# All eight input-projection panels of the second pass from seven half-size products

## The diff under test

In the second pass the eight a and u panels are made from seven products of 8 matmuls each. x is multiplied by its token factor while it is taken from the staging tiles (`norm_x`, VectorE) in place of ScalarE's unnormed copy, so the results need no factor. The sums of activation blocks (`in_sum`) and of weight blocks (`in_weights`) are new VectorE work. The order of the panels changes, both pooling tiles of a group are made on GpSimd once its panel is closed, and the first half panel of v's weights goes to a place of its own, loaded ahead. The squares of the next tokens are taken while the first pass computes attention values times probabilities and its first gate panel; the factors are broadcast at the start of the last down projection instead of near its end.

```diff
+SPLIT_IN = [("a", 0), ("a", 1), ("a", 2), ("u", 0), ("a", 3), ("u", 1), ("u", 2), ("u", 3)]
+POOL_END_AFTER = {("a", 1): 0, ("a", 2): 1, ("a", 3): 2, ("u", 2): 3}
+SPLIT_POOLED = {("a", 2): 0, ("u", 0): 1, ("u", 1): 2}
+
+
+def in_order(p):
+
+    return SPLIT_IN if p == 1 else IN_ORDER
...
-        out += [("wv", vp, kh) for vp, kh in V_PARTS[p]]
-        for stg in IN_ORDER:
+        out += [("wv", vp, kh) for vp, kh in V_PARTS[p] if not v_aside(p, vp, kh)]
+        for stg in in_order(p):
             out.append(("w" + stg[0], stg[1]))
...
+        aext_b = [hx0[:, 2 * T:2 * T + 4 * LX].bitcast(F32).rearrange("p (a n) -> p a n", a=2),
+                  xring[:, :, :].rearrange("p c n -> p (c n)")[:, 0:2 * LX].rearrange("p (a n) -> p a n", a=2)]
...
+        IN = {1: hx[:, 1, :, :], 2: room[0][:, 8 * T:12 * T].bitcast(BF16).rearrange("p (c n) -> p c n", c=HALF),
+              3: H11, 4: H22, 5: room[0][:, 12 * T:16 * T].bitcast(BF16).rearrange("p (c n) -> p c n", c=HALF),
+              6: H21, 7: H12}
+        in_y = [g[:] for g in sgt]
...
+            for n in range(32, 64):
+                stage(n)
             sp.wait_ge(*summed.at("panel", SLOT_OF["down", LAST - 1, 7][0]))
-            for n in range(32, 96):
+            for n in range(64, 76):
                 stage(n)
-            for t in range(2):
-                for i in range(8):
-                    store_y(0, t, i)
+            for i in range(8):
+                store_y(0, 0, i)
+                stage(76 + i)
+            for n in range(84, 96):
+                stage(n)
+            for i in range(8):
+                store_y(0, 1, i)
             for n in range(96, 128):
...
-                gp.wait_ge(*dve_out.at("a", 1, t, 2 * g))
-                gp.wait_ge(*dve_out.at("a", 1, t, 2 * g + 1))
+                gp.wait_ge(*act_out.at("crossed", 1, "wa", g, t == 0))
+                gp.wait_ge(*dve_out.at("made", 1, "wa", g, t))
...
+                    if j == SLOT_OF["down", LAST, 3][0]:
+                        gp.wait_ge(*summed.at("panel", SLOT_OF["up", 21][0]))
+                        gp.dma_start(out=wx_panel, in_=w_v[0, 0, :, :, :].rearrange("p k n -> p (k n)")
+                                     ).then_inc(*v_aside_land.tick())
+                        add_squares_until(0, OUT_ADDS[0] + 32 + 6)
+                        gp.dma_start(out=wsT, in_=wsT_d.rearrange("p (h t) -> p h t", h=8)).then_inc(*C_WST.tick(1))
+                        gp.dma_start(out=bbc, in_=bbc_d.rearrange("p (h t) -> p h t", h=8)).then_inc(*C_BBC.tick(1))
+                        gp.dma_start(out=poolw, in_=pool_w.rearrange("g (ic p) d -> p g ic d", p=128)
+                                     ).then_inc(*C_POOLW.tick(1))
                     continue
...
                 if j >= NSLOT and PANELS[BEFORE[j]][0] == "wa" and SLOT_OF[PANELS[BEFORE[j]]][1] == BEFORE[j]:
-                    pool_tile(PANELS[BEFORE[j]][1], 1)
+                    for t in range(2):
+                        pool_tile(PANELS[BEFORE[j]][1], t)
...
-                        if p == 1 and (t, vp, kh) == (0, 0, 0):
+                        if p == 1 and (t, vp, kh) == (0, 1, 1):
+                            banks.release("stat", "fin", 0, 0)
                             stat("fin", 0, 1)
...
+                def in_product(n, what, m):
+
+                    _, j = panel(p, *what)
+                    r = BANK_OF[m]
+                    if m in (1, 2, 5):
+                        bank("made", p, *what, r)
+                    if n == 0 and m not in (3, 4):
+                        pe.wait_ge(*in_sums.at(m))
+                    if m not in (2, 5):
+                        pe.wait_ge(*in_prepared.at(n, m))
+                    if m == 4:
+                        pe.wait_ge(*act_out.at("second", p, *what))
+                    if m == 3:
+                        pe.wait_ge(*dve_out.at("second_fifth", p, *what))
+                    if m in (7, 6):
+                        pe.wait_ge(*(act_out if what[0] == "wa" else dve_out).at("crossed", p, *what, m == 6))
+                    w = stationary(what, m, j, n)
+                    for k in range(HALF):
+                        mm = pe.matmul(ps[:, banks.bank["made", p, *what, r], :], lhsT=w[:, k, :],
+                                       rhs=moving(what, m, k), start=(m in (1, 2, 5) and k == 0),
+                                       stop=(k == HALF - 1 and m in (7, 6, 1)), skip_group_check=True)
+                    mm.then_inc(*summed.tick("product", p, *what, m))
+
+                for n, (name, g) in enumerate(in_order(p)):
...
+                    if p == 1:
+                        for m in PRODUCTS:
+                            in_product(n, ("w" + name, g), m)
+                            if (name, g, m) == ("u", 3, 1):
+                                pool_mm(p, 3)
+                        close(j)
+                        if (name, g) in SPLIT_POOLED:
+                            if SPLIT_POOLED[name, g] == 0:
+                                pe.wait_ge(*C_POOLW.at(p))
+                            pool_mm(p, SPLIT_POOLED[name, g])
+                        continue
...
-                        if p == 0 and nn == 24:
+                        if p == 0 and nn == 0:
...
-            def staged_to_h(n):
-                _, _, t, c = STAGED[n]
+            def square_of_token(n):
+                _, _, b, c = STAGED[n]
                 act.wait_ge(*xst_land[n % 4].at(n))
-                to_h("mix", G_MIX, 1, t, c, xst[n % 4])
+                act.activation(out=xst[n % 4], in_=xst[n % 4], func=AF.Square,
+                               accum_out=tokss[:, b, c:c + 1]).then_inc(*squared.tick("tok", b, c))
...
+                def in_split(n, name, g):
+
+                    what = ("w" + name, g)
+                    act.wait_ge(*summed.at("product", p, *what, 2))
+                    if n >= 2:
+                        before, gb = SPLIT_IN[n - 2]
+                        act.wait_ge(*dve_out.at("made", p, "w" + before, gb, 1))
+                    else:
+                        act.wait_ge(*squared.at("v", 1, 1, 7))
+                    act.activation(out=in_y[n % 2], in_=psum("made", p, *what, 0), func=AF.Copy
+                                   ).then_inc(*act_out.tick("second", p, *what))
+                    if name == "u":
+                        return
+                    if g == 0:
+                        act.wait_ge(*dve_out.at("y", 0, 1, KC - 1))
+                        act.wait_ge(*x_normed.at(1, KC - 1))
+                    elif g == 1:
+                        for i in range(8):
+                            act.wait_ge(*y_stored[1][i].at(0))
+                    for t in (1, 0):
+                        if g >= 2:
+                            act.wait_ge(*pool_step.at("pbf", p, g - 2, t))
+                        act.wait_ge(*summed.at("product", p, *what, 4 if t else 3))
+                        act.activation(out=aext_of(g, t)[:, 1 - t, HALO:LX], in_=psum("made", p, *what, 1 - t), func=AF.Copy
+                                       ).then_inc(*act_out.tick("crossed", p, *what, t == 0))
...
+                        if p == 0 and 8 <= nth < 24:
+                            square_of_token(32 + nth - 8)
...
+                                for i in range(4 if p == 0 else 0):
+                                    square_of_token(48 + 4 * (2 * t + cc) + i)
...
+            def norm_x(t, c):
+
+                n = STAGE_NO["scl", 1, t, c]
+                dve.wait_ge(*xst_land[n % 4].at(n))
+                dve.wait_ge(*act_out.at("stat", "mix", 1, t))
+                dve.scalar_tensor_tensor(out=hT[:, t, c, :], in0=xst[n % 4], scalar=gv[:, G_MIX + c:G_MIX + c + 1],
+                                         in1=rmix[t][:], op0=ALU.mult, op1=ALU.mult).then_inc(*x_normed.tick(t, c))
...
+                def in_sum(in0, in1, op, m):
+                    dve.tensor_tensor(out=IN[m].rearrange("p c n -> p (c n)"), in0=in0.rearrange("p c n -> p (c n)"),
+                                      in1=in1.rearrange("p c n -> p (c n)"), op=op).then_inc(*in_sums.tick(m))
+
+                def in_weights(n, m):
+
+                    name, g = SPLIT_IN[n]
+                    what = ("w" + name, g)
+                    j = SLOT_OF[what][p]
+                    b11, b12, b21, b22 = blocks(what, j)
+                    extra = wx[:, n % 2, :, :, :]
+                    if m == 7:
+                        dve.wait_ge(*w_land[SLOT[j]].at(j))
+                        if n >= 2:
+                            before, gb = SPLIT_IN[n - 2]
+                            dve.wait_ge(*summed.at("panel", SLOT_OF["w" + before, gb][p]))
+                        else:
+                            dve.wait_ge(*summed.at("v_half", p, 0))
+                        ins = dve.tensor_tensor(out=extra[:, 2], in0=b21, in1=b22, op=ALU.add)
+                    elif m == 4:
+                        ins = dve.tensor_tensor(out=b21, in0=b21, in1=b11, op=ALU.subtract)
```

(143 more changed lines are left out.)

138 lines of the change are left out of this document (60 added, 78 removed).

## The program it belongs to

```python
h = rmsnorm(x, norm_mix_g)
proj = h @ w_in                                   # (B, S, 3072): a 1024 | u 1024 | v 1024
y_pool = multiscale_pool(proj[..., :1024], pool_w, pool_scale)   # trailing means over 2/4/8/16 positions
y_sgu = spatial_gating(proj[..., 1024:], sgu_norm_g, w_spatial, b_spatial)   # u * (W_s rmsnorm(v) + b)
x = x + concatenate([y_pool, y_sgu], -1) @ w_out
x = x + memory_cross_attention(rmsnorm(x), rmsnorm(mem), w_q, w_k, w_v, w_o)
x = x + (silu(rmsnorm(x) @ w_gate) * (rmsnorm(x) @ w_up)) @ w_down
return rmsnorm(x, final_norm_g)
```

## Where the time went without the edit

| | |
|---|---|
| median of 3 runs | 2619.64 us |
| fastest run | 2618.26 us |
| the profiled execution | 2616.2 us |
| its span (slowest core) | 2614.7 us |
| PE busy | 2572.5 us (98%) |
| DVE busy | 1609.9 us (62%) |
| ACT busy | 590.1 us (23%) |
| POOL busy | 386.3 us (15%) |
| PE in the chain that ended last | 90% of the span |
| granted PE clock in the 40 slices of the span | 0.9 or more in each |

### One profiled run, no edit

The page is one execution under the profiler, slowest core; times in us unless marked ns, Lnnn a source line. Parts: engine busy times, 40 slices in busy tenths (PEclk is TensorE's granted clock), DMA queues, the critical chain, the costliest instruction groups (busy, mean ns, idle before and its releaser), DMA issues.

```text
span 2614.7 us, 38441 instructions; the slowest of 8 cores (2604.3 to 2614.7 us)
## 1 busy us (share of the span) xinstructions
PE 2572.5 (98%) x12654; PEld 1223.0 (47%) x12654; DVE 1609.9 (62%) x2521; ACT 590.1 (23%) x1143; POOL 386.3 (15%) x451
## 2 busy tenths in 40 slices
PE   9999999999999999999999999999999999999997
PEld 4566545544444444444444444444444444444443
DVE  4644243366686677677643358547677668668655
ACT  4400234431101101111363104542111110110113
POOL 2000000140000000000051334232000000000015
PEclk9999999999999999999999999999999999999999
DMA  9899988735354445545879437215446445544643
GB/s 237 140 147 169 194 196 192 184 65 97 70 97 91 86 76 99 95 73 113 185 181 254 86 70 173 95 57 98 91 73 104 82 77 93 91 87 74 105 89 129
DMA packets 67965, 308.39 MB, mean 118 GB/s; under 512 B 7488, under 2 KB 9664, under 8 KB 46272
## 3 DMA queue, kind: packets, MB, share of 16 engines
q0 software_dynamic: 41424, 243.84, 51.4%
q1 hardware_dynamic: 26352, 62.09, 7.4%
HBM read 494.68 MB, written 26.74 MB: 199 GB/s over the span
## 4 chain that ended last, share of the span: by engine, by line
PE 90%; DMA 6%; DVE 2%; issue 1%; POOL 0%; ACT 0%; DVEq 0%; ACTq 0%; SPq 0%; POOLq 0%
PE ps L1192 55%; PE ps L933 14%; PE ps L1143 4%; PE ps L1243 4%; PE ps L1064 3%; PE ps L1116 3%; PE ps L966 2%; DMA xst<-x 2%; DMA xT<-x 2%; PE ps L883 2%; DMA vwo_s<-xst 1%; PE ps L899 1%; DVE hT L1919 1%; DVE hx L1583 1%; DMA hx<-w_o 1%
## 5 line engine op out<-in xcount | busy, mean ns | idle before, releaser
L1192 PE MATMUL ps<-hT,wsl 128*128 128x512 bf16 x1344 | 317.5, 379 | 0.0
L1192 PE MATMUL ps<-hx,wsl 128*128 128x512 bf16 x1344 | 303.8, 379 | 0.0
L1192 PE MATMUL ps<-hT,wx 128*128 128x512 bf16 x1344 | 303.8, 379 | 0.0
L933 PE MATMUL ps<-hT,wsl 128*128 128x512 bf16 x1280 | 285.2, 382 | 4.0 <-DVE hT L1919 3.8
L1192 PEld LDWEIGHTS ps<-hT,wx 128*128 128x128 bf16 x1344 | 131.5, 98 | 158.6
L1192 PEld LDWEIGHTS ps<-hx,wsl 128*128 128x128 bf16 x1344 | 131.5, 98 | 158.6
L1192 PEld LDWEIGHTS ps<-hT,wsl 128*128 128x128 bf16 x1344 | 131.5, 98 | 158.6
L1192 PE MATMUL ps<-ym,wx 128*128 128x512 bf16 x864 | 203.3, 379 | 0.0
L933 PEld LDWEIGHTS ps<-hT,wsl 128*128 128x128 bf16 x1280 | 125.3, 98 | 158.1 <-issue 14.7
L683 POOL TENSOR_TENSOR hx<-hx 128x512 f32<-128x512 f32 x119 | 153.1, 1287 | 71.9 <-ACT hx L1287 65.9
L1192 PE MATMUL ps<-hx,wx 128*128 128x512 bf16 x672 | 158.7, 379 | 0.0
(11 more groups left out here) (228 smaller groups left out, 3353.6 us busy)
## 6 DMA issues: line engine op xcount, KB each, us to landing
wsl<-w_gate POOLq DMA_DIRECT2D x44, 1024.0 KB, 8.0
wsl<-w_up POOLq DMA_DIRECT2D x44, 1024.0 KB, 7.9
wsl<-w_down POOLq DMA_DIRECT2D x48, 768.0 KB, 6.4
xst<-x SPq DMA_DIRECT2D x96, 256.0 KB, 5.4
wsl<-w_out POOLq DMA_DIRECT2D x16, 1024.0 KB, 10.4
y<-xT SPq DMA_DIRECT2D x32, 512.0 KB, 12.2
xT<-x POOLq DMA_DIRECT2D x16, 512.0 KB, 30.8
wsl<-w_a POOLq DMA_DIRECT2D x8, 1024.0 KB, 14.5
```

Source lines behind the costliest of these rows:

```text
L933: m = pe.matmul(ps[:, b, :], lhsT=w[:, k, cc * 128:(cc + 1) * 128], rhs=src[:, k, :], start=(k == 0), stop=(k == KC - 1))
L1192: mm = pe.matmul(ps[:, banks.bank["made", p, *what, r], :], lhsT=w[:, k, :], rhs=moving(what, m, k), start=(opens and k == 0), stop=(k == ...
```

## A guess before measuring

TensorE was taken to bound the kernel where the change acts: 13.8 us saved plus 5 at the seam less 5 waiting for VectorE, about 14 us less, 2606 us, within 2596 to 2620; 0.98 for within 2%.

## On the chip

The kernel now needs 0.72% more time.

The changed kernel is slower: 2635.2 and 2638.7 us, against 2618.3 to 2619.6 us for the kernel before; the ratio is 1.0072, 95% interval 1.0055 to 1.0089, about 19 us.

What follows compares the result with a forecast made beforehand.

Steps and rivals of the forecast that it cites:

- its wait for VectorE: Before the output projection: TensorE waits for VectorE after the last three panels, all u panels; taken as 5 us lost.
- The saving, 13.8 us for 64 matmuls: Second pass's input projection: 8 of 64 matmuls fewer in each of eight panels, at 0.216 us each, 13.8 us off TensorE's path.
- The seam between the passes: Between the passes, 30 matmuls short, 6.4 us: x staged earlier and factors no longer last should bring back 5 us.
- VectorE in the u panels: Each u panel asks 13.6 us of VectorE against 12.1 us of TensorE; TensorE waits 4 to 6 us before the output projection.
- The way to 2626 us: First pass's attention: x loads and squares hold up ScalarE, first panel's sums come late, TensorE stands 20 us more; no separate chance.

## Looking back

### Why the prediction was wrong

The forecast was 14 us faster, 2606 us, within 2596 to 2620; measured was 19 us slower, 2635 to 2639 us.

**The main cause** is a wait that the diff doesn't touch, ahead of the first of the new panels. VectorE waits for all sixteen stores of y from the first pass before it touches the products of the first input panel. Before, the last of them was issued at about 1410 us and the panels began at 1444 us (core 7): VectorE waited for none of them. The change puts sixteen passes of norming x and two sums of activation blocks ahead of the passes that make the second half of y, so that on the slowest core the last store is issued at 1449 us, the first panel begins at 1454 us, and VectorE stands until 1475 us. And the panels now need VectorE at once: the third product waits for VectorE's sum of two others. TensorE stood 7.0 to 13.4 us on the eight cores. With only this wait moved to where the place is first written again, the stretch from the v projection to the output projection fell from 147.2 to 133.7 us, 13.5 us, and the kernel was level with the one before (ratio 0.9998, 0.996 to 1.0036).

The step of the prediction that failed is its wait for VectorE: 5 us, looked for in the last panels, with the a panels, the first of which is where TensorE stood longest, said to keep up. It priced VectorE's new work in the u panels alone. The norming of x and the five sums of activation blocks (2.3 us each), which run ahead of the first panel, stand in the sum at nothing, and it didn't ask which waits already in VectorE's program they would push into TensorE's path.

**The saving, 13.8 us for 64 matmuls: right, as far as can be read.** With the stores' wait moved, the x loads ahead of the stores, GpSimd's adds cut short and the loads for the squares cut to an eighth, that stretch came to 128.6 us. One traced wait for a copy of ScalarE's, with the slow matmuls after it, accounts for about 7.4 us of it; what is left is the 121.2 us that 135.0 less 13.8 gives.

**The seam between the passes, 5 us back because x and its factors come earlier: right in part, and given away behind it.** From the feed-forward part to the first v product six cores took 783.5 us, against 789.7 on the mean before, 6.2 us less. But the v projection then took 66.9 us for 57.6: the last x loads of the first tile alternate in one queue with 512 KB stores of y, and TensorE waited for normed x. With all those loads ahead of the stores, v took 58.9 us. Net, seam and v together lost about 3 us where 5 were to be won.

**VectorE in the u panels, 4 to 6 us: wrong place, wrong reason, half of what it cost.** The prediction expected the last three panels to run late under the amount of work. TensorE waited 2.1 and 3.2 us in the first two u panels instead, the same on every core, and with GpSimd's pooling adds cut short it waited in none, and 11.3 us of the stretch went. Not the number of VectorE's instructions is too large; they are held up beside GpSimd. The weight sums that the prediction priced at 1.10 and 1.76 us, from the output projection before, take 0.68 us alone: there too the long ones stand beside adds of GpSimd's (one of 1.75 us at 1586.40 us beside an add of 1.26 us at 1586.35). And most such waits cost more than their length, because TensorE's next eight matmuls run at half rate (3.57 us for 1.89): on core 1, 5.3 us of waiting with two of these is 8.7 us, and eight more slow matmuls (3.02 us for 1.89) and two short waits (0.5 and 0.3 us) that went as well bring it to 10.6.

**The way to 2626 us that the prediction named** (ScalarE held up behind the transfers for the squares, sums late for the first panel, TensorE standing 20 us): the first half was real, but on few cores, and the late sums were not what the first panel waited for. ScalarE waited up to 8.0 us for one token load, and two cores reached the second pass 12 and 8 us late. They were the two slowest of that execution, though, and the slowest core is what is measured. With these loads cut to an eighth, no core lost any of it.

In sum, for the stretch, on the mean of the cores: 147.2 - 121.2 = 26.0 us lost, 13.5 for the stores' wait and 11.3 for GpSimd, each taken away alone. Taken away together with the late x loads they gave back 18.6 us, as the wait for ScalarE's copy grew to 5.0 us on every core. v adds 9.3 us and the squares 8 to 12 on two cores; 5.0 at the start of v and 3.1 after the projection came back, and for the 3.1 no run shows the cause.

### What to carry to other kernels

When a change reorders an engine's work, list the waits in that engine's program ahead of what the bottleneck will now need, those that the diff doesn't touch above all: one that was always met long before may be the new limit. A wait belongs just ahead of the instruction that needs it, not at the head of a stage. Loads that feed the bottleneck go ahead of stores in a shared queue: here the stage that they feed took 58.9 us in place of 66.9. And price VectorE's sums in a stretch by who runs beside them: one of 128x1024 took 0.68 us alone and up to 2.42 us beside GpSimd's adds.

### What the runs showed of the hardware

**VectorE beside GpSimd.** VectorE in the changed kernel, core 1:

```profile
1499.94 2.15 DVE L1785 TENSOR_TENSOR wsl<-wsl 128x1024 bf16<-128x1024 bf16 x1
1502.01 2.42 DVE L1787 TENSOR_TENSOR wx<-wsl 128x1024 bf16<-128x1024 bf16 x1
1504.35 0.68 DVE L1937 TENSOR_TENSOR sgt<-ps,sgt 128x512 f32<-128x512 f32 x1
1504.95 2.18 DVE L1789 TENSOR_TENSOR wx<-wsl 128x1024 bf16<-128x1024 bf16 x1
```

and GpSimd at the same time:

```profile
1499.60 4.28 POOL L789 TENSOR_TENSOR xT<-xT 128x1054 f32<-128x1054 f32 x2 [0.15 <-POOL carry L785]
...
1504.64 4.28 POOL L789 TENSOR_TENSOR xT<-xT 128x1054 f32<-128x1054 f32 x2
```

A sum with both inputs in SBUF grows from 0.68 to as much as 2.42 us while GpSimd adds; the one at 1504.35, with one input in PSUM, keeps its 0.68 us. The Trainium skill, page "SBUF — State Buffer", section "Who interferes with whom", states that a VectorE instruction with two SBUF inputs contends with a GpSimd instruction that reads SBUF, over a port pair that they share and that is an exclusive lock, and that one with at most one SBUF input, outside the two-port modes, doesn't. The trace agrees: one GpSimd add takes 4.28 / 2 = 2.14 us, and a sum that starts beside it takes 2.15 to 2.42 us, about as long as the add and more than three times the sum alone.

**The clock after a short wait.** Granted clock on core 1 of the changed kernel behind waits of 13.40, 2.10 and 3.20 us (span, PE busy us and count, clock, DMA share, GB/s):

```profile
1476.00:1480.00 4.00, 3.34 (x9) 0.50 0.00 2
1522.00:1530.00 8.00, 5.90 (x20) 0.79 0.00 0
1554.00:1562.00 8.00, 5.76 (x14) 0.57 0.02 7
```

After the 13.4 us wait TensorE ran at the lower of its two levels, 0.50 of full speed (1.2 for 2.4 GHz), and its next eight matmuls took 3.50 us for 1.89. After waits of only 2.10 and 3.20 us it was the same (3.57 us). After one of 1.69 us, and after one of 2.27 us in the kernel with only the stores' wait moved, the rate stayed whole. Nor does the length of the wait decide: on core 7 waits of 2.13 and 3.20 us in the same two places were followed by eight matmuls in 1.89 us, with a granted clock of 1.00 behind the second. So about 1.7 us come on top of many such waits, but not of all. The Trainium skill, page "TensorE: Matmul & The Clock Gate", section "What's actually happening", has the idle engine at 1.2 GHz; by that rule the slow matmuls behind the waits are the clock, and the granted 0.50 agrees.
